# Own tokens normalised in the keys' stage and kept in device memory, instead of in a stage of their own

## The chip, the cores and the metric

The kernel runs on the 8 cores of one Trainium2 chip. Each core has five engines that run their own instruction streams and meet only at semaphores: TensorE (PE, matmuls), VectorE (DVE), ScalarE (ACT), GpSimd (POOL) and SyncE (SP, which here only issues DMAs). Cores 0 to 3 work on the first batch entry, cores 4 to 7 on the second; each core owns 2048 tokens of its sequence of 8192. No data passes between cores. The metric is the device time of the slowest core, in microseconds.

## The reference, cut to what matters

One layer, width 1024. Both token mixers and the gates read the same normalised input.

```python
z = rms_norm(x, norm1_g) @ w_in
u, v, c_q, c_kv, k_rope, gate_logits = jnp.split(z, cuts, axis=-1)
y_a = gmlp_branch(u, v, ...)            # u, v: gated mixer over chunks of 128 tokens
y_b = mla_branch(c_q, c_kv, k_rope, positions, ...)   # 8 heads, over all 8192 keys
gates = jax.nn.sigmoid(gate_logits).reshape(B, S, 2, D)
x = x + (gates[:, :, 0, :] * y_a + gates[:, :, 1, :] * y_b) @ w_out
x = x + conv_gated_mlp(x, norm2_g, w_up, conv_w, conv_b, w_down)
```

`rms_norm(x, g)` is `x * rsqrt(mean(x * x) + 1e-6) * g` over the 1024 channels, in fp32.

## The kernel before, in words

Activations are kept transposed: channels on the 128 partitions (8 groups `k` of them), tokens along the free dimension. All on-chip memory is one buffer `big`, cut up by hand (`Mem.alloc` and `free`; two tiles may use the same bytes in different stages). The order of the work on each engine is written out by hand, one function per engine (`sp_prog`, `pe_prog`, `act_prog`, `dve_prog`, `pool_prog`), and each engine works strictly in its order. `phase_end(e, n)` is a barrier: every engine waits until all have come to it. The stages:

1. Keys' stage (L396, L538, L1028, L1318, L1660): the sequence comes in 16 tiles of 512 tokens from `xkv`, which is ordered so that the core's own 2048 tokens are tiles 12 to 15, and the 128 tokens to the left and right of them (or others, at the ends of the sequence) are the first 256 of tile 11. GpSimd loads a tile as bf16 into one of four buffers `xb` (`load_x`, L1648), four tiles ahead. For each tile VectorE squares it (`x_squares`), TensorE sums (`x_sum`), and ScalarE makes the reciprocal root mean square, `rx[t % 2]` (`x_rstd`, L989). TensorE projects to the key/value rank (`ckv`) and the rotary part (`kr`); VectorE does `eps_term`, `k_norms(t-2)`, `x_squares(t+1)`, `c_mean(t)`, `kr_scale(t)`, `c_norm(t)` (writes `kvnT`) and `kr_rope(t)` (writes `Us`), in this order. SyncE copies the halves of `Us` crosswise (`Usw`) and fetches the next tables, and GpSimd adds them to `RT` (L1661) and issues the load of tile t + 4. TensorE also makes the keys' norms of the tile before (`norms_1` to `norms_3`).
2. Query-rank and query stage (from `cq(0)` and `cq_mean(0)`, L1353): the own tokens, still in `xb`, are projected to the query rank, in five pieces `CQ` of which the first has 2 tokens; each `cq(p)` from p = 2 waits for `cq_norm(p-1)`. The result `cqn` is then expanded to the queries `QN`, `QR`. Barrier 1.
3. Attention: 16 blocks (8 heads, 2 halves of the own tokens) of 64 key tiles. `QX` holds swapped copies of the queries' rope part, `KX` swapped copies of the keys. The keys and values of the next head are made during the second half of a head (`made_at`); SyncE swaps the keys into `KX` as they come. At its end GpSimd loads `wCb`, the weights of `u` and `v`. Barrier 2.
4. Norm stage (L441 to L445, L795 to L803, L1139 to L1153, L1459 to L1466, L1682 to L1691): the own and neighbouring tokens, 2304 in all, are loaded from `xq` in fp32 in five pieces `XT` (2 MB each, the last 1 MB) into two buffers `cxs`, squared by GpSimd (six groups) and ScalarE (two), summed by TensorE, and scaled by VectorE into `xnq` (bf16). Barrier 3.
5. Gated mixer (`v_chunk`, `u_tile`, `mix`): 18 chunks of 128 tokens, weights `wCb`, input `xnq`. Barrier 4.
6. Gates and branch outputs (L865 on; `xnq` again), output projection, second norm, convolutional MLP.

Of the kernel before, what the change touches and what calls it, by code (L numbers as in the profile page):

```python
# [26 lines left out]
XT = [(0, 512), (512, 512), (1024, 512), (1536, 512), (2048, 256)]  # L27
# [61 lines left out]
def build():  # L89
# [47 lines left out]
    wkv = k3(mem.alloc(2 * 2048, BF16, "kv"), 2)  # L137
# [53 lines left out]
    QR = mem.alloc(H * 1024, BF16, "QR", top=True).rearrange("p (h n) -> p h n", h=H)  # L191
# [27 lines left out]
    mem.free("QR", "B", "kv")  # L219

    xnq = k3(mem.alloc(8 * NXQ, BF16, "xnq"), 8)
    cxs = [None, None]
    csq = [None, None]
    clnv = [None, None]
    for i in range(2):
        cxs[i] = k3(mem.alloc(8 * 512, F32, "cxs"), 8)
        csq[i] = k3(mem.alloc(8 * 512, BF16, "cxs"), 8)
        clnv[i] = mem.alloc(512, F32, "cxs")
    mem.free("cxs")
    wsT = mem.alloc(1024, BF16, "c2")  # L230
    bsb = mem.alloc(1024, F32, "c2")
# [230 lines left out]
    def pe_prog(e):  # L462
# [332 lines left out]
        for pr in PAIRS:  # L795
            for i in pr:
                o, n = i % 2, XT[i][1]
                e.wait_ge(c_sqp, i + 1)
                e.wait_ge(c_sqa, i + 1)
                if i >= 2:  # L800
                    e.wait_ge(c_xn, i - 1)
                chain(e, PB[4 * o][:, 0:n], [(ones, csq[o][:, k, 0:n]) for k in range(8)]).then_inc(c_ss, 1)
        phase_end(e, 3)  # L803
# [62 lines left out]
        for f in range(8):  # L866
            w = w3b[f % 2]
            e.wait_ge(d_w3[f % 2], 64 * (f // 2 + 1))
            for j in range(5):
                d0, n, s0 = QTILES[j]  # L870
                cs = slice(d0, d0 + n)
                o = gi % 2
                if gi >= 2:
# [96 lines left out]
    def act_prog(e):  # L970
# [168 lines left out]
        for pr in PAIRS:  # L1139
            for i in pr:  # L1140
                o, n = i % 2, XT[i][1]
                e.wait_ge(d_cxs[o], 16 * (i // 2 + 1))
                if i >= 2:
                    e.wait_ge(c_ss, i - 1)
                act(csq[o][:, 2, 0:n], cxs[o][:, 2, 0:n], AF.Square)
                act(csq[o][:, 5, 0:n], cxs[o][:, 5, 0:n], AF.Square).then_inc(c_sqa, 1)
            for i in pr:
                o, n = i % 2, XT[i][1]
                e.wait_ge(c_ss, i + 1)
                act(clnv[o][:, 0:n], PB[4 * o][:, 0:n], AF.Ln, scale=1.0 / D, bias=epsc).then_inc(c_ln, 1)  # L1150
                e.wait_ge(c_ln, i + 1)
                act(PB[4 * o][:, 0:n], clnv[o][:, 0:n], AF.Exp, scale=-0.5).then_inc(c_rs, 1)
        phase_end(e, 3)  # L1153

# [70 lines left out]
    def dve_prog(e):  # L1225
# [232 lines left out]

        for i, (c0, n) in enumerate(XT):  # L1459
            o = i % 2  # L1460
            e.wait_ge(c_rs, i + 1)
            inst = None
            for k in range(8):
                inst = stt(xnq[:, k, c0:c0 + n], cxs[o][:, k, 0:n], col("n1g", k), PB[4 * o][:, 0:n])
            inst.then_inc(c_xn, 1)
        phase_end(e, 3)  # L1466

# [170 lines left out]
    def pool_prog(e):  # L1638
# [21 lines left out]
        for t in range(16):  # L1660
            e.wait_ge(a_U, t + 1)  # L1661
            e.wait_ge(d_sw[t % 2], 32 * (t // 2 + 1))
            tt(RT[:, t * 512:(t + 1) * 512], Us[t % 2], Usw[t % 2], ALU.add).then_inc(a_rt, 1)
            if t + NX < 16:
# [17 lines left out]
        for i, (c0, n) in enumerate(XT):  # L1682
            o = i % 2
            e.wait_ge(d_cxs[o], 16 * (i // 2 + 1))
            if i >= 2:
                e.wait_ge(c_ss, i - 1)
            inst = None
            for k in (0, 1, 3, 4, 6, 7):
                inst = tt(csq[o][:, k, 0:n], cxs[o][:, k, 0:n], cxs[o][:, k, 0:n], ALU.mult)
            inst.then_inc(c_sqp, 1)  # L1690
        phase_end(e, 3)  # L1691

        e.dma_start(out=wsT, in_=wsT_d, max_dma_last_dim=4096).then_inc(d_cst, 16)
# [196 lines left out]
```

## Time and profile before

| | us |
|---|---|
| median of 3 runs (lowest to highest) | 2911.7 (2907.69 to 2912.84) |
| the profiled execution | 2910.43 |
| its span, slowest core (core 6) | 2908.9 |
| spans of the eight cores | 2887.5 to 2908.9 |
| TensorE busy | 2542.1 (87%) |
| VectorE busy | 1964.6 (68%) |
| ScalarE busy | 1715.8 (59%) |
| GpSimd busy | 398.5 (14%) |

The profile is of one execution, on the slowest core. Busy time is an average over stages with different limits; the span is from the first to the last instruction. L321 is the helper that issues chains of matmuls, L972 that of ScalarE's activations, L1228 and L1237 those of VectorE's fused and plain two-input operations, L1640 that of GpSimd's, so that many operations share a line. KB in the DMA rows is what is written; a load that converts fp32 to bf16 reads twice that.

### The profile page before, as it was taken

What the parts mean: (1) busy time and instruction counts of PE and PEld (TensorE: products, weight loads), DVE (VectorE), ACT (ScalarE), POOL (GpSimd) and SP (SyncE); (2) the same over time, 40 slices, a digit from 0 to 9 for tenths busy, and PEclk for the clock granted to TensorE, in tenths of its full rate; (3) what the DMA queues carried; (4) which work ended last, traced back from release to release, by engine and by line L of the source; (5) the groups of instructions that cost most, each with busy time, mean ns of one, the idle gap of its engine ahead of it and who ended that gap; (6) DMA issues with size and microseconds to landing.
All of it is one profiled execution on the core that took longest, in us unless ns stands there. A gap on an engine that the chain in (4) does not pass through costs nothing.

```text
span 2908.9 us, 59463 instructions; the slowest of 8 cores (2887.5 to 2908.9 us)
## 1 busy us (share of the span) xinstructions
PE 2542.1 (87%) x19769; PEld 1236.8 (43%) x19901; DVE 1964.6 (68%) x1768; ACT 1715.8 (59%) x1923; POOL 398.5 (14%) x356
## 2 busy tenths in 40 slices
PE   4887668999999999999999999289499998999989
PEld 1433234453544546354454633034244444444434
DVE  4443477998999989899998989345111156744971
ACT  4555556898888889898898989122011113421430
POOL 1110230000000000000000000323232223421430
PEclk9999889999999999999999999689799999999999
DMA  9651121010000001000000130300543134665655
GB/s 197 127 111 33 24 64 30 5 28 1 22 11 13 20 4 27 3 22 11 13 20 3 27 61 1 130 11 1 87 39 34 15 102 51 73 104 94 72 70 118
DMA packets 134143, 136.92 MB, mean 47 GB/s; under 512 B 42720, under 2 KB 105312, under 8 KB 133472
## 3 DMA queue, kind: packets, MB, share of 16 engines
q0 software_dynamic: 91200, 69.51, 17.8%
q1 hardware_dynamic: 42656, 63.59, 8.0%
q8 instruction: 179, 2.93, 0.4%
q14 instruction: 108, 0.88, 0.1%
HBM read 161.67 MB, written 8.39 MB: 58 GB/s over the span
## 4 chain that ended last, share of the span: by engine, by line
PE 74%; DVE 8%; issue 6%; ACT 5%; DMA 4%; POOL 2%; DVEq 0%; ACTq 0%; POOLq 0%; SPq 0%
PE psum L321 28%; PE psum L692 8%; PE psum L696 6%; PE psum L694 6%; PE psum L719 6%; PE psum L710 6%; ACT big L972 5%; PE psum L963 5%; DVE big L1237 4%; DVE big L1228 3%; DMA big<-wup 2%; PE psum L737 1%; PE psum L749 1%; POOL big L1640 1%; DMA big<-xq 1%
## 5 line engine op out<-in xcount | busy, mean ns | idle before, releaser
L972 ACT ACTIVATE big<-psum,big 128x1024 bf16<-128x1024 f32 (+2 forms) x1171 | 1264.8, 1097 | 428.8 <-PE psum L321 299.9
L1237 DVE TENSOR_TENSOR big<-big 128x2048 f32<-128x2048 bf16 (+6 forms) x589 | 1239.1, 2108 | 112.1 <-ACT big L972 74.5
L321 PE MATMUL psum<-big 128*128 128x512 bf16 (+4 forms) x5539 | 1065.9, 344 | 269.8 <-ACT big L972 77.3
L321 PEld LDWEIGHTS psum<-big 128*128 128x128 bf16 x5657 | 469.2, 99 | 815.5 <-issue 357.1
L972 ACT ACTIVATE big<-psum 128x512 bf16<-128x512 f32 (+5 forms) x506 | 309.1, 641 | 455.8 <-PE psum L321 409.1
L1228 DVE SCALAR_TENSOR_TENSOR big<-psum,big 128x1023 f32<-128x1023 f32 (+6 forms) x438 | 354.2, 835 | 122.8 <-PE psum L321 76.4
L692 PE MATMUL psum<-big 64*128 64x512 bf16 x1024 | 383.5, 375 | 54.9 <-ACT big L972 27.7
L693 PE MATMUL psum<-big 64*128 64x512 bf16 x1024 | 388.8, 380 | 0.0
L695 PE MATMUL psum<-big 64*128 64x512 bf16 x1024 | 385.0, 376 | 0.0
L697 PE MATMUL psum<-big 64*128 64x512 bf16 x1024 | 385.0, 376 | 0.0
L696 PE MATMUL psum<-big 64*128 64x512 bf16 x1024 | 384.2, 375 | 0.0
L694 PE MATMUL psum<-big 64*128 64x512 bf16 x1024 | 383.7, 375 | 0.0
L1237 DVE TENSOR_TENSOR big<-psum,big 128x512 f32<-128x512 f32 (+3 forms) x174 | 98.9, 601 | 414.3 <-ACT big L972 233.9
L710 PE MATMUL psum<-big 64*128 64x512 bf16 x1024 | 302.8, 376 | 7.8 <-ACT big L972 7.4
L719 PE MATMUL psum<-big 64*128 64x512 bf16 x1024 | 302.9, 376 | 0.5 <-PE psum L711 0.5
L711 PE MATMUL psum<-big 64*128 64x512 bf16 x1024 | 303.2, 376 | 0.0
L720 PE MATMUL psum<-big 64*128 64x512 bf16 x1024 | 303.1, 376 | 0.0
L1640 POOL TENSOR_TENSOR big<-big 128x512 bf16<-128x512 f32 (+3 forms) x156 | 175.0, 1135 | 794.0 <-DMA big<-big 303.4
L972 ACT ACTIVATE big<-big 128x512 f32<-128x512 f32 (+6 forms) x212 | 158.5, 761 | 144.4 <-DVE big L1237 53.6
L692 PEld LDWEIGHTS psum<-big 64*128 64x128 bf16 x1024 | 95.2, 93 | 285.8 <-issue 258.9
L1646 POOL DMA_DIRECT2D big<-wC x8 | 4.3, 570 | 1257.9 <-PE psum L752 1257.9
L963 PE MATMUL psum<-big 128*128 128x512 bf16 x658 | 146.7, 379 | 0.7
(96 smaller groups left out, 2084.4 us busy)
## 6 DMA issues: line engine op xcount, KB each, us to landing
big<-wup POOLq DMA_DIRECT2D x44, 512.0 KB, 6.2
big<-big SPq DMA_DIRECT2D x288, 64.0 KB, 2.0
big<-xkv POOLq DMA_DIRECT2D x16, 1024.0 KB, 10.0
big<-xq SPq DMA_DIRECT2D x8, 2048.0 KB, 13.2
big<-wdn POOLq DMA_DIRECT2D x16, 704.0 KB, 9.4
big<-big SPq DMA_DIRECT2D x80, 128.0 KB, 2.4
out<-big SPq DMA_DIRECT2D x16, 512.0 KB, 8.0
big<-wC POOLq DMA_DIRECT2D x8, 512.0 KB, 18.5
```

Of the source, the lines that this page charges most:

```text
L321: inst = e.matmul(out, lhsT=l, rhs=rh, start=(i == 0), stop=(i == len(pairs) - 1))
L692: e.matmul(sa, lhsT=RT[LO, ks], rhs=QR[LO, h, qx], start=True, stop=False, skip_group_check=True)
L693: e.matmul(sb, lhsT=RT[HI, ks], rhs=QR[HI, h, qx], start=True, stop=False, skip_group_check=True)
L694: e.matmul(sa, lhsT=KT[LO, ks], rhs=QN[LO, h, qa], start=False, stop=False, skip_group_check=True)
L695: e.matmul(sb, lhsT=KT[HI, ks], rhs=QN[HI, h, qb], start=False, stop=False, skip_group_check=True)
L696: e.matmul(sa, lhsT=KX[LO, ks], rhs=QX[LO, h, qx], start=False, stop=True, skip_group_check=True).then_inc(p_sa, 1)
L697: e.matmul(sb, lhsT=KX[HI, ks], rhs=QX[HI, h, qx], start=False, stop=True, skip_group_check=True).then_inc(p_s, 1)
L710: e.matmul(PB[4], lhsT=VV[LO, ks], rhs=Pb[n % NP][LO, 0:512], start=first, stop=False, skip_group_check=True).then_inc(p_v1a, 1)
L719: e.matmul(PB[5], lhsT=VV[LO, ks], rhs=Pb[n % NP][LO, 512:1024], start=False, stop=last, skip_group_check=True).then_inc(p_v2a, 1)
L972: return e.activation(out=out, in_=in_, func=func, **kw)
L1228: return e.scalar_tensor_tensor(out=out, in0=in0, scalar=scalar, in1=in1, op0=op0, op1=op1)
L1237: return e.tensor_tensor(out=out, in0=in0, in1=in1, op=op)
```

## The change

The norm stage and its barrier go. Two fp32 buffers `xf` (2 groups of channels x 512 tokens) and two bf16 buffers `xo` of the same shape lie in the room of `cqn`, which isn't written yet. There are 20 pairs m: five pieces `XT`, now with the neighbours (256 tokens, tile 11) first, four pairs of channel groups each. During tile step t, 12 to 15, VectorE does the four pairs of tile t - 1, `x_norm`, between its other operations, with that tile's `rx`; the last four follow the loop. GpSimd loads the pairs, SyncE writes each to `xs` in device memory (`spill`). VectorE then waits until all are written. ScalarE's `x_rstd(t)` waits for the pairs that still use its buffer. In the last head SyncE loads the pieces into `xnt[0]` (room of `QR`, heads 0 to 3), `xnt[1]` (of `QX`), `xnh` and `xnt[2]` (room of `wkv`), and after the barrier `xnt[3]`. `xn(k, c0, n)` picks the right one, and the mixer and the gates read through it.

```diff
-XT = [(0, 512), (512, 512), (1024, 512), (1536, 512), (2048, 256)]
+XT = [(2048, 256), (0, 512), (512, 512), (1024, 512), (1536, 512)]
...
+    xs = nc.dram_tensor("xs", [5, 128, 4096], BF16, kind="Internal").ap()
...
+    xf = [k3(cqn[:, i * 2048:(i + 1) * 2048].bitcast(F32), 2) for i in range(2)]
+    xo = [cqn[:, 4096 + i * 1024:5120 + i * 1024] for i in range(2)]
...
+    xnt = [k3(a, 8) for a in (qr_[:, 0:4096], qx_[:, 0:4096], xn2, mem.alloc(4096, BF16, "xn"))]
+    xnh = k3(qr_[:, 4096:6144], 8)
+    wsT = qr_[:, 6144:7168]
+    bsb = qx_[:, 4096:6144].bitcast(F32)
...
# SyncE
+        def spill(m):
+            i = m // 4
+            n = XT[i][1]
+            e.wait_ge(a_xn, m + 1)
+            e.dma_start(out=xs[i][:, 2 * (m % 4) * n:2 * (m % 4 + 1) * n], in_=xo[m % 2][:, 0:2 * n]).then_inc(d_xs[m % 2], 16)
+
         for t in range(16):
+            if t >= 12:
+                spill(4 * (t - 12))
+                spill(4 * (t - 12) + 1)
             e.wait_ge(a_U, t + 1)
...
             if t + 2 < 16:
                 table(t + 2)
+            if t >= 12:
+                spill(4 * (t - 12) + 2)
+                spill(4 * (t - 12) + 3)
...
+        for m in range(16, 20):
+            spill(m)
...
+        e.wait_ge(p_s, 128 * (H - 1))
+        e.wait_ge(d_xs[0], 160)
+        e.wait_ge(d_xs[1], 160)
+        e.dma_start(out=xnt[0], in_=xs[1].rearrange("p (k n) -> p k n", k=8)).then_inc(d_xn[0], 16)
+        e.dma_start(out=xnt[1], in_=xs[2].rearrange("p (k n) -> p k n", k=8)).then_inc(d_xn[1], 16)
+        e.dma_start(out=xnh, in_=xs[0][:, 0:2048].rearrange("p (k n) -> p k n", k=8)).then_inc(d_xn[4], 16)
+        e.dma_start(out=bsb, in_=bs_d.partition_broadcast(128)).then_inc(d_csp, 16)
+        e.wait_ge(k_mm, 16 * H)
+        e.wait_ge(w_mm, 16 * H)
+        e.dma_start(out=xnt[2], in_=xs[3].rearrange("p (k n) -> p k n", k=8)).then_inc(d_xn[2], 16)
         e.wait_ge(s_phase, 8)
-        for i, (c0, n) in enumerate(XT):
...
+        e.dma_start(out=xnt[3], in_=xs[4].rearrange("p (k n) -> p k n", k=8)).then_inc(d_xn[3], 16)
# TensorE, gated mixer
+            e.wait_ge(d_xn[CH[ci][1]], 16)
...
# ScalarE, x_rstd
+            if t >= 13:
+                e.wait_ge(a_xn, 4 * (t - 12))
             act(rx[t % 2], lnx, AF.Exp, scale=-0.5).then_inc(a_rx, 1)
...
# VectorE
+        def x_norm(m):
+            i = m // 4
+            n = XT[i][1]
+            e.wait_ge(d_xf[m % 2], 16 * (m // 2 + 1))
+            if m >= 2:
+                e.wait_ge(d_xs[m % 2], 16 * (m // 2))
+            inst = None
+            for kk in range(2):
+                inst = stt(xo[m % 2][:, kk * n:(kk + 1) * n], xf[m % 2][:, kk, 0:n], col("n1g", 2 * (m % 4) + kk), rx[(11 + i) % 2][:, 0:n])
+            inst.then_inc(a_xn, 1)
...
             if t + 1 < 16:
                 x_squares(t + 1)
+            if t >= 12:
+                x_norm(4 * (t - 12))
             c_mean(t)
+            if t >= 12:
+                x_norm(4 * (t - 12) + 1)
             kr_scale(t)
             c_norm(t)
+            if t >= 12:
+                x_norm(4 * (t - 12) + 2)
             kr_rope(t)
+            if t >= 12:
+                x_norm(4 * (t - 12) + 3)
         k_norms(14)
+        for m in range(16, 20):
+            x_norm(m)
+        e.wait_ge(d_xs[0], 160)
+        e.wait_ge(d_xs[1], 160)
...
# GpSimd
+        def load_xf(m):
+            c0, n = XT[m // 4]
+            if m >= 2:
+                e.wait_ge(a_xn, m - 1)
+            e.dma_start(out=xf[m % 2][:, :, 0:n], in_=xq3[:, 2 * (m % 4):2 * (m % 4) + 2, c0:c0 + n]).then_inc(d_xf[m % 2], 16)
...
         for t in range(16):
+            if t >= 12:
+                load_xf(4 * (t - 12) + 2)
+                load_xf(4 * (t - 12) + 3)
             e.wait_ge(a_U, t + 1)
...
                 load_x(t + NX)
+            if t >= 11:
+                load_xf(4 * (t - 11))
+                load_xf(4 * (t - 11) + 1)
+        load_xf(18)
+        load_xf(19)
...
+        e.wait_ge(p_s, 128 * (H - 1))
+        e.dma_start(out=wsT, in_=wsT_d, max_dma_last_dim=4096).then_inc(d_cst, 16)
```

Some of the mixer's and gates' scratch tiles (`vsq`, `mt`, `gA`, `gB`, `gm1`) move into the rooms of `QR` and `QX`.

## Rows read from the trace of the kernel before

**Rows 1.** Windows: us, busy by engine with counts, PE clock, DMA share, GB/s.

```profile
1831.00:1896.00 65.00, 14.50 (x36) 4.83 (x38) 21.95 (x33) 10.47 (x18) 27.55 (x30) 0.55 0.44 145
1831.00:1833.00 2.00, 0.00 (x0) 0.00 (x0) 0.53 (x1) 0.00 (x0) 0.00 (x0) 0.50 0.00 0
```

**Rows 2.** Chain of waits, around the norm stage: start, us, what.

```profile
1830.30 1.22 DVE big L1237
1831.65 11.86 DMA big<-xq
...
1880.39 5.37 DVE big L1228 x8
...
1901.54 4.43 PE psum L321 x10
```

**Rows 3.** Timeline, VectorE, keys' stage: start, us, line, operands, idle before.

```profile
214.64 0.69 DVE L1228 SCALAR_TENSOR_TENSOR big<-psum,big 128x512 f32<-128x512 f32 x1 [1.52 <-PE psum L321]
...
218.35 0.74 DVE L1228 SCALAR_TENSOR_TENSOR big<-big 128x512 f32<-128x512 f32 x1
...
243.67 0.69 DVE L1228 SCALAR_TENSOR_TENSOR big<-psum,big 128x512 f32<-128x512 f32 x1 [2.71 <-PE psum L321]
...
246.06 1.40 DVE L1228 SCALAR_TENSOR_TENSOR big<-psum,big 128x512 bf16<-128x512 f32 x2
247.38 0.74 DVE L1228 SCALAR_TENSOR_TENSOR big<-big 128x512 f32<-128x512 f32 x1
...
258.04 0.69 DVE L1228 SCALAR_TENSOR_TENSOR big<-psum,big 128x512 f32<-128x512 f32 x1 [4.63 <-PE psum L321]
...
277.94 0.16 DVE L1228 SCALAR_TENSOR_TENSOR big<-psum,big 128x2 f32<-128x2 f32 x1 [12.87 <-PE psum L321]
```

**Rows 4.** Timeline, GpSimd, keys' stage.

```profile
210.92 0.74 POOL L1649 DMA_DIRECT2D big<-xkv  x1
222.86 1.26 POOL L1640 TENSOR_TENSOR big<-big 128x512 bf16<-128x512 f32 x1 [11.21 <-DMA big<-big]
...
251.29 1.27 POOL L1640 TENSOR_TENSOR big<-big 128x512 bf16<-128x512 f32 x1 [13.44 <-DMA big<-big]
```

**Rows 5.** DMA issues of 205 to 215 us: KB each, us to landing.

```profile
big<-xkv POOLq DMA_DIRECT2D x1, 1024.0 KB, 11.1
```

**Rows 6.** DMA issues of 1886 to 1905 us.

```profile
big<-xq SPq DMA_DIRECT2D x1, 1024.0 KB, 5.2
big<-bs SPq DMA_DIRECT2D x1, 512.0 KB, 3.9
big<-wsT POOLq DMA_DIRECT2D x1, 256.0 KB, 4.8
```

**Rows 7.** DMA issues of the whole span.

```profile
big<-wup POOLq DMA_DIRECT2D x44, 512.0 KB, 6.2
...
out<-big SPq DMA_DIRECT2D x16, 512.0 KB, 8.0
```

**Rows 8.** Lines by form, VectorE, 1850 to 1905 us.

```profile
L1228 DVE SCALAR_TENSOR_TENSOR big<-big,psum 128x512 bf16<-128x512 f32 x32 | 21.4, 742 | 40.0 <-ACT psum L972 40.0
L1228 DVE SCALAR_TENSOR_TENSOR big<-big,psum 128x256 bf16<-128x256 f32 x8 | 3.2, 476 | 5.1 <-ACT psum L972 5.1
```

**Rows 9.** Windows in the keys' and the query-rank stage.

```profile
237.00:251.00 14.00, 11.18 (x83) 5.49 (x83) 6.80 (x11) 8.00 (x15) 0.85 (x1) 1.00 0.14 31
278.00:280.00 2.00, 0.00 (x0) 0.00 (x0) 0.95 (x7) 1.59 (x5) 0.00 (x0) 1.00 0.00 0
282.00:284.00 2.00, 2.00 (x6) 0.74 (x5) 0.00 (x0) 0.00 (x0) 0.00 (x0) 0.50 0.00 0
```

**Rows 10.** Timeline, TensorE, query-rank stage.

```profile
272.29 5.39 PE L321 MATMUL psum<-big 128*128 128x512 bf16 x26
...
306.42 8.70 PE L321 MATMUL psum<-big 128*128 128x512 bf16 x26 [4.98 <-DVE big L1228]
```

**Rows 11.** Tile wC: ns min/median/max, first and last start.

```profile
L1646 POOL DMA_DIRECT2D big<-wC x8: 548/572/592, 1675.3 to 1679.0; - x8
```

More of the change, by code:

```diff
@@ L136, in build @@
     lnsc = mem.alloc(1, F32)
-    wkv = k3(mem.alloc(2 * 2048, BF16, "kv"), 2)
+    wkv = mem.alloc(2 * 2048, BF16, "wkv")
+    xn2 = wkv
+    wkv = k3(wkv, 2)
     kvnT = mem.alloc(2 * S, BF16, "kvn")
@@ L190, in build @@
     QN = mem.alloc(H * NQ, BF16, "QN", top=True).rearrange("p (h n) -> p h n", h=H)
-    QR = mem.alloc(H * 1024, BF16, "QR", top=True).rearrange("p (h n) -> p h n", h=H)
+    QR = mem.alloc(H * 1024, BF16, "QR", top=True)
+    qr_ = QR
+    QR = QR.rearrange("p (h n) -> p h n", h=H)
     OT = QN
@@ L198, in build @@
     mem.free("wuq", "cqn", "tab", "sl")
-    QX = mem.alloc(H * 1024, BF16, "QR").rearrange("p (h n) -> p h n", h=H)
+    QX = mem.alloc(H * 1024, BF16, "QR")
+    qx_ = QX
+    QX = QX.rearrange("p (h n) -> p h n", h=H)
     KT = mem.alloc(S, BF16, "B")
@@ L218, in build @@
     hinv = KX[:, 7264:7296].bitcast(F32)
[L219 to L231, printed above, removed]
+    mem.free("B", "kv")
+    xnt = [k3(a, 8) for a in (qr_[:, 0:4096], qx_[:, 0:4096], xn2, mem.alloc(4096, BF16, "xn"))]
+    xnh = k3(qr_[:, 4096:6144], 8)
+    wsT = qr_[:, 6144:7168]
+    bsb = qx_[:, 4096:6144].bitcast(F32)
     Bc = mem.alloc(1024, F32, "c2")
@@ L237, in build @@
     vln = [mem.alloc(1024, BF16, "c2") for _ in range(4)]
-    vsq = [mem.alloc(1024, BF16, "c2") for _ in range(2)]
+    vsq = [qr_[:, 7168:8192], qx_[:, 6144:7168]]
     vst = [mem.alloc(28, F32, "c2") for _ in range(2)]
-    mt = [mem.alloc(512, F32, "c2") for _ in range(2)]
+    mt = [qx_[:, 7168:8192].bitcast(F32), mem.alloc(512, F32, "c2")]
     mem.free("c2", "kvn")
-    gA = [mem.alloc(512, F32, "c3", top=True) for _ in range(2)]
-    gB = [mem.alloc(512, F32, "c3", top=True) for _ in range(2)]
-    gm1 = [mem.alloc(512, F32, "c3", top=True) for _ in range(2)]
+    gA = [qr_[:, 6144 + i * 1024:7168 + i * 1024].bitcast(F32) for i in range(2)]
+    gB = [qx_[:, 4096 + i * 1024:5120 + i * 1024].bitcast(F32) for i in range(2)]
+    gm1 = [qx_[:, 6144 + i * 1024:7168 + i * 1024].bitcast(F32) for i in range(2)]
     gm2 = [mem.alloc(512, F32, "c3", top=True) for _ in range(2)]
@@ L250, in build @@
     w3b = [[k3(mem.alloc(8 * 128, BF16, "w3"), 8) for _ in range(4)] for _ in range(2)]
-    mem.free("w3", "c3", "QN", "yT", "xnq")
+    mem.free("w3", "c3", "QN", "yT", "xn", "QR", "wkv")
     hT += [k3(mem.alloc(8 * n, F32, "hT"), 8) for n in (512, 512, 512, 2)]
@@ L275, in build @@
     d_tq = sem("d_tq")
-    d_cxs = [sem("d_cxs%d" % i) for i in range(2)]
+    d_xf = [sem("d_xf%d" % i) for i in range(2)]
+    d_xs = [sem("d_xs%d" % i) for i in range(2)]
+    d_xn = [sem("d_xn%d" % i) for i in range(5)]
+    a_xn = sem("a_xn")
     d_h = [sem("d_h%d" % i) for i in range(5)]
@@ L348, in build, with xn @@
     SEGS = [(i, n) for i, (_, n, _) in enumerate(QTILES)]
+    def xn(k, c0, n):
+        return xnt[c0 // 512][:, k, c0 % 512:c0 % 512 + n] if c0 < TQ else xnh[:, k, c0 - TQ:c0 - TQ + n]
     NBLK = 2 * H
-    PAIRS = [(0, 1), (2, 3), (4,)]
     CQ = (4, 0, 1, 2, 3)
@@ L792, in pe_prog @@
         phase_end(e, 2)
[L795 to L803, printed above, removed]
         e.wait_ge(d_wC, 128)
@@ L808, in u_tile @@
             d0, n, s0 = QTILES[j]
+            e.wait_ge(d_xn[j], 16)
             for f in range(8):
@@ L812, in u_tile @@
                     e.wait_ge(u_act, i - 1)
-                chain(e, PB[4 + f % 2][:, 0:n], [(wCb[:, k, f * 128:(f + 1) * 128], xnq[:, k, s0:s0 + n]) for k in range(8)]).then_inc(u_mm, 1)
+                chain(e, PB[4 + f % 2][:, 0:n], [(wCb[:, k, f * 128:(f + 1) * 128], xn(k, s0, n)) for k in range(8)]).then_inc(u_mm, 1)
         def v_chunk(ci):
@@ L819, in v_chunk @@
                 e.wait_ge(g_act, ci - 1)
+            e.wait_ge(d_xn[CH[ci][1]], 16)
             inst = None
             for half in range(2):
-                inst = chain(e, PB[b + half], [(xnq[:, k, c0:c0 + 128], wCb[:, k, 1024 + half * 512:1536 + half * 512]) for k in range(8)])
+                inst = chain(e, PB[b + half], [(xn(k, c0, 128), wCb[:, k, 1024 + half * 512:1536 + half * 512]) for k in range(8)])
             inst.then_inc(g_mm, 1)
@@ L861, in pe_prog @@
         inst.then_inc(x_mm, 1)
-        phase_end(e, 4)
+        phase_end(e, 3)
         gi = 0
@@ L875, in pe_prog @@
                 chain(e, PB[4 * o][:, 0:n], [(w[0][:, k, :], yT[:, k, cs]) for k in range(8)])
-                chain(e, PB[4 * o + 1][:, 0:n], [(w[1][:, k, :], xnq[:, k, s0:s0 + n]) for k in range(8)])
+                chain(e, PB[4 * o + 1][:, 0:n], [(w[1][:, k, :], xn(k, s0, n)) for k in range(8)])
                 chain(e, PB[4 * o + 2][:, 0:n], [(w[2][:, k, :], OT[:, k, cs]) for k in range(8)])
-                chain(e, PB[4 * o + 3][:, 0:n], [(w[3][:, k, :], xnq[:, k, s0:s0 + n]) for k in range(8)]).then_inc(m_mm, 1)
+                chain(e, PB[4 * o + 3][:, 0:n], [(w[3][:, k, :], xn(k, s0, n)) for k in range(8)]).then_inc(m_mm, 1)
                 gi += 1
@@ L1137, in act_prog @@
         phase_end(e, 2)
[L1139 to L1153, printed above, removed]
         for j in range(5):
@@ L1167, in act_prog @@
                 act(uT[:, f, 0:n], PB[4 + f % 2][:, 0:n], AF.Gelu_apprx_tanh).then_inc(u_act, 1)
-        phase_end(e, 4)
+        phase_end(e, 3)
         gi = 0
@@ L1457, in dve_prog @@
         phase_end(e, 2)
[L1459 to L1466, printed above, removed]
         e.memset(mhalf, -0.5).then_inc(v_const, 1)
@@ L1541, in dve_prog @@
             tt(yT[:, :, 2048 + side], ht[:, :, side], uT[:, :, side], ALU.mult).then_inc(x_t, 1)
-        phase_end(e, 4)
+        phase_end(e, 3)
         gi = 0
@@ L1679, in pool_prog @@
         wload(wCb, wC_d[:, 0:2048], 8, d_wC)
+        e.wait_ge(p_s, 128 * (H - 1))
+        e.dma_start(out=wsT, in_=wsT_d, max_dma_last_dim=4096).then_inc(d_cst, 16)
         phase_end(e, 2)
[L1682 to L1693, printed above, removed]
         e.wait_ge(v_const, 2)
@@ L1709, in pool_prog @@
             v_pow(j + 1)
-        phase_end(e, 4)
+        phase_end(e, 3)
         def load_w3(f):
```

6 lines of the change are left out of this document (removed).

## The prediction

> **What bounds the kernel now.** The kernel is a row of stages, and a stage that stands alone in time is worth its whole length. I read the windows by stage first. In the norm stage every engine is idle most of the time: TensorE is busy 14.5 of 65 us, GpSimd, the busiest, 27.6, and the DMA engines 44% [rows 1]. The chain of waits says what it consists of: the attention stage's last VectorE operation ends at 1831.5, then a DMA of `xq` is waited for, later come squares, sums and scalings, and the first matmul of the next stage starts at 1901.54 [rows 2]. So 1901.54 - 1831.65 = 69.9 us hang on this stage alone.
>
> The change moves that work to the keys' stage, so I read next the VectorE timeline of its last tile steps. A step is 258.04 - 243.67 = 14.4 us from one `c_mean` to the next [rows 3], of which VectorE is busy about half (6.8 of 14 us [rows 9]). It looks as if there were room. But VectorE works in order, and each pair of steps in it is a link of the step's own chain: from `c_mean` at 243.67 to the end of `kr_rope` at 248.12 are 4.45 us [rows 3]. Anything that VectorE waits for inside delays the tile.
>
> **The change part by part.**
>
> *Removed: the norm stage*, 69.9 us, its barrier included. What comes next is the first chunk of the gated mixer, whose weights were issued at 1675 to 1679 [rows 11]; it now also waits for `d_xn[0]`. That load is issued by SyncE when its last swap of head 7 is done and the last head has begun, about where GpSimd's `wC` loads pass the same counters, so some 150 us ahead of use [rows 11]. The first three loads, `bs` and `wsT` cost nothing: the last head covers them. The fourth, 1 MB behind the barrier, is wanted by chunk 12, dozens of us into the mixer. The mixer's first ten matmuls take 443 ns each, at the slow clock, after the norm stage [rows 2]; the clock at 1831 to 1833 is 0.50 too [rows 1], so this start-up is paid as before and nothing is booked for it.
>
> *Added on VectorE*: 40 products in 20 pairs. In the norm stage eight of 128x512 took 5.37 us, 0.67 each [rows 2]; the 256-wide ones took 3.2/8 = 0.40 [rows 8]. A pair is 1.35 us, in the first step 0.8.
>
> *Added waits, the real cost.* There are two buffers `xf`. GpSimd issues load m when pair m-2 is done, and a step has four pairs. So within a step pairs 2 and 3 can't be preloaded: pair 2 must wait for one whole round (pair 0 ends, issue, landing). And the next step's first two loads stand in GpSimd's program behind the add of `RT`, which waits for `kr_rope` and its swap through SyncE. That add starts 222.86 - 219.09 = 3.8 us after `kr_rope` in one step and 251.29 - 248.12 = 3.2 in another [rows 3, 4], and takes 1.3; I take 3.5 + 1.3.
>
> The landing time L of a load of 512 KB isn't in the trace. Nearest rows: `wsT` reads the same 512 KB on the same queue (it is written as half) in 4.8 us; SyncE's `bs`, 512 KB, lands in 3.9; 1 MB of `xq` in 5.2 [rows 6]; `wup`, which reads 1 MB, in 6.2 [rows 7]; the last `xkv`, which reads 2 MB, in 11.1 [rows 5]. I take 4.8, with ends 3.9 and 11.1. For the half-sized loads of the first step I take 3.9. A semaphore with its issue is 0.3 us before, 0.1 after a landing: estimates from the small gaps of the rows.
>
> Step 12. Load 0 is issued behind the last `xkv` load at 210.92 + 0.74 = 211.7 [rows 4]. That load lands at 222.0 [rows 5]; 256 KB at its rate (2 MB in 11.1 us) are 1.4 more: pair 0 can start at 223.4, where VectorE would be ready at 213. `c_mean` moves from 214.64 to 224.2 (+9.5). Load 2 is issued at 224.5 and lands at 228.4; pair 2 and `kr_rope` end at 229.9 (before: 219.09).
>
> Here a rule of the Trainium skill speaks against the change (DMA: Bandwidth & Descriptors, "Issuing engines are not separate DMA queues"): transfers of all issuers run on the same 16 DMA engines and interleave, so the new loads and spills also share with the swaps. Without it load 0 would land near 216 and the sum would be some 7 us better; with it, as summed here. The 11.1 us of [rows 5] agree with it.
>
> Step 13. 229.9 + 3.5 + 1.3 + 0.1 + 4.8 = 239.6; pair 4 ends at 240.9 (call such an end E).
>
> A step from E on. Load of pair 2 of the step lands at 0.3 + 4.8 = 5.1, pair 2 ends at 6.55, `kr_rope` at 7.3, the `RT` add at 7.3 + 4.8 = 12.1, next load lands at 17.0, next pair ends at 18.5. A step takes 18.5 instead of 14.4. VectorE's own work between (the rest of the pairs, `eps_term`, `k_norms`, `x_squares`) ends near 14 and hides in it, as do the spills: SyncE waits for a pair that VectorE does before the `kr_rope` whose swap stands next in SyncE's program. ScalarE's `x_rstd` now waits for pair 3, which ends 1.7 us after `kr_rope`; it started later than that before. So E = 240.9, 259.4, 277.9, and `c_mean` of step 15 moves from 258.04 to 277.9: +19.9.
>
> The end. After E = 277.9 the pairs of tile 15 follow without other work to hide them: pair 16 ends at +18.5, load 18 lands at 18.5 + 0.3 + 4.8 = 23.6, pairs 18 and 19 end at 26.5, and VectorE waits until the last spill is written. A spill of 256 KB is bounded by 3.9 (`bs` [rows 6]) and 8.0 us (`out`, 512 KB to memory [rows 7]); with 3.9, `cq_mean(0)` runs at +30.7 = 308.6, where it ran at 277.94 [rows 3]. So +30.7 us at the one point through which the rest must pass.
>
> *Clock.* TensorE then stands still before the second rank projection. There 26 matmuls took 5.39 us at first and 8.70 later [rows 10], and after 2 us without a matmul the clock is 0.50 [rows 9]. At 443 ns they would be 11.5. Three such chains follow: between 0 and about 9 us more; I take 4.
>
> Sum: -69.9 + 30.7 + 4 = -35.2 us, on the profiled execution's 2910.4 (span 2908.9 and 1.5 around it): 2875.2. The median of the runs shown, 2911.7, is 1.3 above it: **2876**.
>
> **The rivals.**
>
> *B, the loads are quick.* L = 3.9 as for `bs` and no clock term. Nine landings stand in a row (loads 2, 4, 6, 8, 10, 12, 14, 16, 18), so 9 x 0.9 = 8 less, and 4: 2864. For it: the DMA engines are 14% busy in these steps [rows 9]. Against: software issue, and eight cores that load at once.
>
> *C, the clock falls in the steps.* From the end of `c_norm` (247.46) to the next `c_mean` (258.04) are 10.6 us [rows 3], about 80% of them TensorE (11.2 of 14 us [rows 9]). At half clock they are 19; `c_norm` ends near E + 4.2, so a step is 23.2 instead of 18.5: three times 4.7, and the rank projections at their worst, 5 more: 2896. For it: the 0.50 after short rests [rows 9]. Against: TensorE would still be 60% busy. The Trainium skill has this as a rule (TensorE: Matmul & The Clock Gate, "HAM oscillation — how this bites in real kernels"): a loop whose waits return every round starts each round cold; by it C is what happens. The clock of 1.00 in today's steps [rows 9] doesn't test it.
>
> *D, slower than before.* One mechanism: the landing in the loop pair, load, pair. With L = 11.1, as the last `xkv` had, nine landings cost 9 x 6.3 = 57 more: 2933. It decides from L = 4.8 + 35/9 = 8.7 us. For it: spills, swaps and table copies run beside the loads, and `out` took 8.0 for 512 KB [rows 7]. Against: `wup` reads double in 6.2.
>
> *E, it doesn't do what it says*: the mixer starts late because a load in the last head is late or the barrier is waited for anyway. A load of 1 MB costs at most 8 us if issued at the barrier: 2884. The 150 us of lead speak against it.
>
> **How the numbers follow.** Forecast 50%, B 17%, C 21%, D 10%, E 2%. The range goes from just below B to above C and stops short of D: 2861 to 2906, with about 2 in 10 outside, D and the far edges of B and C. No change means within 0.2% (5.8 us), about what a measurement of this kernel can tell. All but D are faster: 90%. Of D's tenth 2 are within, 8 slower.
>
> **What would show it.** The norm stage's rows are gone and the first mixer matmul starts within 1 us of the barrier. In the keys' stage, `c_mean` of step 12 starts near 224, step spacing is near 18.5, VectorE's long idles stand before the new products and are ended by a DMA of `xq`; `cq_mean(0)` runs near 309. Landing of the 512 KB loads: 4.8. If the spacing is above 22 with PE clock below 1.00, C; if the landing is above 8, D; if it is under 4, B. The forecast is wrong if the keys' stage grows by less than 22 or more than 50 us, or if the attention stage changes by more than 5.

## The result, and the profile after

The changed kernel takes 0.9885 of the time before, 95% interval 0.9859 to 0.991: on 2910.6 us that is 2877 us, 33.5 us less. (Two of its four executions had the cores of one die at a lower clock, 3197 and 3233 us; they are left out here.) The profiled execution took 2873.45 us, spans 2855.6 to 2871.9, slowest core 5.

| stage, mean over the 8 cores, us | before | after | |
|---|---|---|---|
| start to `cq_mean(0)` (keys' stage) | 278.4 | 311.4 | +33.0 |
| `cq_mean(0)` to barrier 2 (queries, attention) | 1552.6 | 1553.6 | +1.0 |
| barrier 2 to the end of the mixer | 218.0 | 150.4 | -67.6 |
| rest | 847.3 | 849.9 | +2.6 |
| span | 2896.3 | 2865.3 | -31.0 |

Two stages moved, one up and one down. Inside the keys' stage, start of `c_mean(t)` for the last four steps (in VectorE's timeline the only fused product of 128x512 that reads PSUM and writes fp32), and of `cq_mean(0)`, as means over the cores:

| | c_mean(12) | (13) | (14) | (15) | cq_mean(0) |
|---|---|---|---|---|---|
| before | 215.6 | 230.0 | 244.6 | 259.0 | 278.4 |
| predicted (for core 6) | 224.2 | 240.9 | 259.4 | 277.9 | 308.6 |
| after | 222.5 | 241.4 | 262.1 | 280.5 | 311.4 |

VectorE's timeline shows what stands in those steps. These lines of after answer to [rows 3]; columns as there, L1234 is the fused product, `big<-big` a pair of `x_norm` (x2), a pair and `kr_rope` (x3), these and the next pair (x5), or two pairs of the last tile (x4):

```profile
221.98 0.88 DVE L1234 SCALAR_TENSOR_TENSOR big<-big 128x256 bf16<-128x256 f32 x2 [7.96 <-DMA big<-xq]
222.78 0.68 DVE L1234 SCALAR_TENSOR_TENSOR big<-psum,big 128x512 f32<-128x512 f32 x1
...
242.64 1.41 DVE L1234 SCALAR_TENSOR_TENSOR big<-big 128x512 bf16<-128x512 f32 x2 [6.84 <-DMA big<-xq]
243.97 0.69 DVE L1234 SCALAR_TENSOR_TENSOR big<-psum,big 128x512 f32<-128x512 f32 x1
...
251.02 2.08 DVE L1234 SCALAR_TENSOR_TENSOR big<-big 128x512 bf16<-128x512 f32 x3 [3.13 <-DMA big<-xq]
...
265.10 1.41 DVE L1234 SCALAR_TENSOR_TENSOR big<-big 128x512 bf16<-128x512 f32 x2 [5.43 <-DMA big<-xq]
...
273.69 3.58 DVE L1234 SCALAR_TENSOR_TENSOR big<-big 128x512 bf16<-128x512 f32 x5 [3.34 <-DMA big<-xq]
...
285.04 1.41 DVE L1234 SCALAR_TENSOR_TENSOR big<-big 128x512 bf16<-128x512 f32 x2 [5.70 <-DMA big<-xq]
...
292.48 2.08 DVE L1234 SCALAR_TENSOR_TENSOR big<-big 128x512 bf16<-128x512 f32 x3 [2.00 <-DMA big<-xq]
...
303.44 2.79 DVE L1234 SCALAR_TENSOR_TENSOR big<-big 128x512 bf16<-128x512 f32 x4 [6.70 <-DMA big<-xq]
...
316.83 0.16 DVE L1234 SCALAR_TENSOR_TENSOR big<-psum,big 128x2 f32<-128x2 f32 x1 [2.68 <-DMA xs<-big]
```

The number in brackets is idle time of VectorE. In each of the steps 13 to 15 there are two idle stretches of 2 to 7 us, both ended by a DMA of `xq`: ahead of the first pair (242.64, 265.10, 285.04) and ahead of the third (251.02, 273.69, 292.48). `c_mean` follows a pair at once; where it waited for TensorE before, it doesn't any more. GpSimd, answering to [rows 4]:

```profile
211.68 1.47 POOL L1676 DMA_DIRECT2D big<-xq  x2
...
233.69 3.23 POOL L1661 TENSOR_TENSOR big<-big 128x512 bf16<-128x512 f32 x1 [8.16 <-DMA big<-big]
236.87 1.44 POOL L1676 DMA_DIRECT2D big<-xq  x2
244.61 0.72 POOL L1676 DMA_DIRECT2D big<-xq  x1 [6.30 <-DVE big L1234]
```

The two loads for the next step go out (236.87) only when the `RT` add (L1661) is done, and the third (244.61) when the step's first pair is. The chain of waits from 215 to 320 us runs through exactly these; one step of it (start, us, what):

```profile
257.47 7.46 DMA big<-xq
...
265.77 0.75 DVE big L1234
...
267.07 6.46 DMA big<-xq
...
274.36 1.42 DVE big L1234 x2
...
276.46 2.48 DMA big<-big
279.08 0.50 POOL big L1661
...
280.29 4.59 DMA big<-xq
```

That is the load of the first pair, the pair, the load of the third, that pair with `kr_rope`, the swap, the add, and the next load. Over the 105 us, 56.5% of this chain are loads of `xq`, 11.0% swaps, 12.9% fused products of VectorE and 1.8% matmuls. DMA issues from 226 to 314 us, KB each and median us to landing:

```profile
big<-xq POOLq DMA_DIRECT2D x16, 512.0 KB, 5.9
xs<-big SPq DMA_DIRECT2D x15, 256.0 KB, 3.6
big<-big SPq DMA_DIRECT2D x8, 128.0 KB, 2.3
```

The other side of the account is the barrier: pieces of the chain of waits, answering to [rows 2], and the windows around it (us, busy of the five engines, PE clock, DMA share, GB/s):

```profile
1869.19 1.23 DVE big L1243
1870.82 9.34 PE psum L326 x34
```

```profile
1870.00:1872.00 2.00, 1.18 (x3) 0.43 (x4) 0.48 (x2) 0.00 (x0) 0.00 (x0) 0.50 0.27 33
1872.00:1874.00 2.00, 2.00 (x6) 0.73 (x5) 0.00 (x0) 0.00 (x0) 0.00 (x0) 0.50 0.85 352
```

Between the last VectorE operation of the attention stage and the mixer's first matmul 0.4 us are left (1869.19 + 1.23 to 1870.82). The clock there is 0.50, and the ten matmuls after the norm stage took 443 ns each [rows 2], so this start-up is slow in both.

### The profile page after: what moved, and what is told of

Read it like the earlier page. It is cut to its first block, busy times and chain, and to the rows that moved or that the text cites. A ratio compares the mean times of both kernels' runs of the same rounds, so it can differ in the third digit from the quotient of the medians.

```text
span 2871.9 us, 59559 instructions; the slowest of 8 cores (2855.6 to 2871.9 us)
## 1 busy us (share of the span) xinstructions
PE 2539.7 (88%) x19861; PEld 1230.6 (43%) x19861; DVE 1958.0 (68%) x1768; ACT 1705.1 (59%) x1903; POOL 386.7 (13%) x346
## 4 chain that ended last, share of the span: by engine, by line
PE 74%; DVE 8%; DMA 6%; issue 5%; ACT 5%; POOL 1%; POOLq 0%; DVEq 0%; SPq 0%; ACTq 0%
PE psum L326 28%; PE psum L720 8%; PE psum L724 6%; PE psum L722 6%; PE psum L747 6%; PE psum L738 6%; PE psum L983 5%; ACT big L992 5%; DVE big L1243 5%; DVE big L1234 3%; DMA big<-xq 2%; DMA big<-wup 1%; PE psum L765 1%; PE psum L777 1%; DMA big<-big 1%
## 5 line engine op out<-in xcount | busy, mean ns | idle before, releaser
L326 PEld LDWEIGHTS psum<-big 128*128 128x128 bf16 x5617 | 462.9, 99 | 776.8 <-issue 316.9
L720 PE MATMUL psum<-big 64*128 64x512 bf16 x1024 | 383.5, 375 | 57.2 <-ACT big L992 30.7
L1234 DVE SCALAR_TENSOR_TENSOR big<-psum,big 128x1023 f32<-128x1023 f32 (+6 forms) x438 | 354.2, 835 | 98.1 <-PE psum L326 50.9
L1661 POOL TENSOR_TENSOR big<-big 128x512 bf16<-128x512 f32 (+4 forms) x126 | 149.1, 1192 | 734.4 <-DMA big<-big 283.8
```

What stands on the lines that cost most here:

```text
L326: inst = e.matmul(out, lhsT=l, rhs=rh, start=(i == 0), stop=(i == len(pairs) - 1))
L720: e.matmul(sa, lhsT=RT[LO, ks], rhs=QR[LO, h, qx], start=True, stop=False, skip_group_check=True)
L1234: return e.scalar_tensor_tensor(out=out, in0=in0, scalar=scalar, in1=in1, op0=op0, op1=op1)
```

## The experiments

Times are given as the ratio to the kernel before, measured beside them: 2910.8 us for e1 to e4, 2908.7 for e5 to e8, 2915.3 for e9. "Growth" is the mean over the cores of `cq_mean(0)` less 278.4; it is 33.0 in the changed kernel.

**e4_removal_alone.** Only the removal: the tokens go to `xs` unnormalised.

```diff
 # SyncE, spill(m), for the first pair of each piece
+                e.dma_start(out=xs[i][:, 0:8 * n]..., in_=k3(xb[(12 + i) % 4], 8)[:, :, 0:n]).then_inc(d_xs[i % 2], 16)
 # x_norm, load_xf and the wait of x_rstd for pairs left out
```

> The own tokens are written to xs by SyncE straight from xb, without being normalised: the products, their loads and their waits are left out, so the mixer and the gates get tokens that aren't normalised. The norm stage is gone and the reads in the last head stay. If removal is worth what its rows said: the keys' stage is within 2 us of the kernel before and the time is 69.9 less, 2838 to 2845, so the changed kernel's remaining 33 to 36 us all lie in the keys' stage. Rival (part of the gain is lost later, in the attention stage or at the mixer's start): 2848 or more.

Ratio 0.9774 (0.9759 to 0.9788), 2845 us, 66 less; the slowest spans differ by 2908.9 - 2838.3 = 70.6. Growth 1.2, `c_mean` steps of 14.4, 14.7, 14.4 as before, and 1552.7 us from `cq_mean(0)` to barrier 2. From barrier 2 to the end of the mixer it takes 151.2 us as a mean, 66.8 less than before; the 69.9 of [rows 2] were those of the slowest core. So the removal is worth about what its rows said, the writes and reads of `xs` cost next to nothing, and of 33.0 us growth 31.8 come with the pairs and their loads. Against this run the changed kernel is 32 us slower (0.9885 to 0.9774).

**e1_own_from_xb.** The own tiles' pairs read the bf16 tile that still lies in `xb`, and their loads are left out.

```diff
-            e.wait_ge(d_xf[m % 2], 16 * (m // 2 + 1))
+            if m < 4:
+                e.wait_ge(d_xf[m % 2], 16 * (m // 2 + 1))
...
+                src = xf[m % 2][:, kk, 0:n] if m < 4 else k3(xb[(11 + i) % NX], 8)[:, 2 * (m % 4) + kk, :]
```

> The pairs of the four own tiles (4 to 19) take their input from the bf16 tile that still lies in xb; only the four pairs of the neighbours are loaded. VectorE's products, the spills and the reads in the last head stay. Loop theory (the keys' stage grew by a chain of landings and by the link over the RT add): the step of 20 to 22.5 us falls to 15 to 15.5, c_mean of step 12 stays near 223, cq_mean(0) runs at 289 to 295 instead of 308 to 317, and the time is 2854 to 2864. Rival (VectorE's own 24 us of added products and TensorE's lower clock are the growth): steps stay at 19 or more and the time within 5 us of the changed kernel's 2877.

Ratio 0.9819 (0.9803 to 0.9836), 2858 us. Growth 10.3; steps 16.1, 14.5, 14.5. VectorE, slowest core (4):

```profile
222.55 0.88 DVE L1234 SCALAR_TENSOR_TENSOR big<-big 128x256 bf16<-128x256 f32 x2 [9.54 <-DMA big<-xq]
...
237.72 1.40 DVE L1234 SCALAR_TENSOR_TENSOR big<-big 128x512 bf16<-128x512 bf16 x2
...
268.38 0.69 DVE L1234 SCALAR_TENSOR_TENSOR big<-psum,big 128x512 f32<-128x512 f32 x1 [2.83 <-PE psum L326]
...
288.95 0.16 DVE L1234 SCALAR_TENSOR_TENSOR big<-psum,big 128x2 f32<-128x2 f32 x1 [2.71 <-DMA xs<-big]
```

The same 40 products in the same places (a pair is 1.40 us), and a step is back at 14.5, with TensorE ending the idle before `c_mean` again. VectorE's own work fits into the idle time it had; the rival, that this work is the growth, falls. Its other half, the lower clock, this run doesn't test: from 239.4 to 268.4 us the clock of e1 is 1.00, so it came back together with the shorter steps. That the clock isn't what held the changed kernel is read from its chain of waits, with 1.8% of matmuls in it. What stays is the first wait, 9.54 us at 222.55, behind the last `xkv` load.

**e3_loads_doubled.** Each load has another of the same bytes ahead of it on its queue, and the pair waits for both.

```diff
+            e.dma_start(out=dup[m]..., in_=xq3[:, 2 * (m % 4):2 * (m % 4) + 2, c0:c0 + n]).then_inc(d_xf[m % 2], 16)
             e.dma_start(out=xf[m % 2][:, :, 0:n], in_=xq3[...]).then_inc(d_xf[m % 2], 16)
```

> Each of the 20 loads is preceded on its queue by a second transfer of the same bytes from xq into a scratch area of device memory, which is waited for with it. Loop theory: nine landings in a row each become 1.5 to 3.5 us longer, cq_mean(0) 14 to 30 us later, time 2891 to 2907. Rival (the loads are mostly hidden, VectorE's work sets the step): less than 5 us.

2918.1 and 2921.1 us, 0.25% and 0.35% slower than before. Growth 73.8, so 40.8 more than the changed kernel; steps 25.0, 30.2, 26.5. The expected range, 14 to 30, was too low. The DMA issues (226 to 350 us) say why:

```profile
dup<-xq POOLq DMA_DIRECT2D x16, 512.0 KB, 7.9
big<-xq POOLq DMA_DIRECT2D x16, 512.0 KB, 8.9
xs<-big SPq DMA_DIRECT2D x15, 256.0 KB, 6.0
```

The load lands 8.9 us after its issue, which itself is 0.7 later: 9.6 against 5.9, 3.7 us more per landing (not 1.5 to 3.5), and spills take 6.0 instead of 3.6. Nine times 3.7 are 33 of the 40.8; the rest isn't assigned. This is rival D at work. An estimate on the line through these two points: the change stops paying at a landing, issue included, near 9 us (5.9 + 3.7 x 33.5/40.8).

**e2_load_before_add.** On GpSimd, the first load of the next step moves ahead of the `RT` add.

```diff
                 load_xf(4 * (t - 12) + 3)
+                load_xf(4 * (t - 11))
             e.wait_ge(a_U, t + 1)
```

> Only the order on GpSimd: the load of a step's first pair is issued ahead of the RT add of the step before, the load of its second pair stays behind it. Loop theory: pair 4k is no longer late, but pair 5 still comes some 7 us after the add; a step is 3 to 4 us shorter, cq_mean(0) runs 8 to 12 earlier than in the changed kernel, time 2865 to 2870. Rival (VectorE's work and the clock): no change, 2877. Second rival (only the landing time counts, not its place): no change either, and the idle time moves from one pair to the next.

Ratio 0.9887 (0.9868 to 0.9905): no gain, against my expectation. Growth 33.4. The steps are 16.5, 20.2, 19.6 and the end 32.1 (changed kernel: 18.9, 20.7, 18.3 and 30.9). The idle ahead of a step's first pair shrinks to 1 us and is ended by `xs<-big`, and one of 1 to 4 us appears ahead of the second. Core 3:

```profile
259.32 1.58 DVE L1234 SCALAR_TENSOR_TENSOR big<-big 128x512 bf16<-128x512 f32 x2 [0.76 <-DMA xs<-big]
...
265.19 1.42 DVE L1234 SCALAR_TENSOR_TENSOR big<-big 128x512 bf16<-128x512 f32 x2 [3.57 <-DMA big<-xq]
```

That is what the second rival said: the wait moves to the next pair. A spill is now waited for as well, for 5.32 us ahead of pair 16 (297.48), and the swaps land in 5.7 us (median) instead of 2.3.

**e7_fourth_pair_before_rope.** This was to free both loads.

```diff
+            if t >= 12:
+                x_norm(4 * (t - 12) + 3)
             kr_rope(t)
-            if t >= 12:
-                x_norm(4 * (t - 12) + 3)
 # GpSimd: both load_xf(4 * (t - 11)) and + 1 ahead of the wait for a_U
```

> The fp32 loads as in the changed kernel, but the fourth pair of a step is done ahead of kr_rope, and both first loads of the next step are issued ahead of the RT add. It tests why the run with one load ahead of the add gained nothing: if its second load, still behind the add, took the place of the first as what is late, this one frees both: steps of about 18 us instead of 20 to 22.5, cq_mean(0) at 300 to 304 instead of 311, time 2865 to 2871. Rival (the spill of pair m-2, which stands behind the swap and the tables in SyncE's program, is what VectorE then waits for): the idle ahead of pair 4k is ended by xs, cq_mean(0) at 308 or later, no gain.

2876.4 and 2879.9 us: no gain. Growth 36.7. VectorE and SyncE, core 3:

```profile
240.96 1.41 DVE L1234 SCALAR_TENSOR_TENSOR big<-big 128x512 bf16<-128x512 f32 x2 [2.65 <-DMA xs<-big]
...
263.02 1.42 DVE L1234 SCALAR_TENSOR_TENSOR big<-big 128x512 bf16<-128x512 f32 x2 [5.55 <-DMA xs<-big]
...
282.10 1.81 DVE L1234 SCALAR_TENSOR_TENSOR big<-big 128x512 bf16<-128x512 f32 x2 [5.28 <-DMA xs<-big]
...
304.16 2.86 DVE L1234 SCALAR_TENSOR_TENSOR big<-big 128x512 bf16<-128x512 f32 x4 [6.77 <-DMA xs<-big]
```

```profile
254.01 0.50 SPq L417 DMA_DIRECT2D big<-big  x1
254.56 0.58 SPq L418 DMA_DIRECT2D big<-big  x1
255.23 2.41 SPq L400 DMA_DIRECT2D big<-big  x4
257.74 9.01 SPq L406 DMA_DIRECT2D xs<-big  x4
```

The rival that I had written down holds: the first pair of each step now waits for a spill. It writes into the buffer of two pairs back, and that one's spill stands in SyncE's program behind the swap (254.01, 254.56) and four table copies (255.23 to 257.7). Steps 14 and 15 have no table copies, and their waits are no shorter (5.28 and 6.77 us): there the spill goes out right behind the swap and takes 5.4 and 5.9 us to land. In the changed kernel this wait is there too, hidden behind the later load: on core 5 such a spill landed at 261.75 and the load at 264.94.

**e9_spills_before_swap.** This is e7 with all four spills of a step ahead of the swap.

```diff
-                spill(4 * (t - 12))
-                spill(4 * (t - 12) + 1)
+                for q in range(4):
+                    spill(4 * (t - 12) + q)
             e.wait_ge(a_U, t + 1)
 # and the two spills behind the tables go
```

> As e7_fourth_pair_before_rope, and SyncE issues all four spills of a step ahead of the swap and the tables. If after the loads it is the place of the spills on SyncE that VectorE waits for: no idle ahead of pair 4k ended by xs, steps of 17.5 to 19 us instead of 20 to 22, cq_mean(0) at 300 to 306 instead of 315, time 2864 to 2871. If the landing times alone set the step (a load and a spill in turn for each pair): cq_mean(0) at 311 or later and no gain on 2877.

Ratio 0.9865 (0.9841 to 0.9889), 0.2% better than the changed kernel and inside its interval; 2864 to 2871 us were expected and 2872.7 to 2878.0 measured. Growth 31.6. The steps did fall, to 16.2, 17.0, 19.6, and `c_mean(15)` starts at 276.2 instead of 280.5; but the end takes 33.8 instead of 30.9. Issues of core 5 from 226 to 314 us:

```profile
big<-xq POOLq DMA_DIRECT2D x16, 512.0 KB, 6.2
xs<-big SPq DMA_DIRECT2D x16, 256.0 KB, 3.9
big<-big SPq DMA_DIRECT2D x8, 128.0 KB, 6.5
```

```profile
300.35 1.35 POOL L1658 TENSOR_TENSOR big<-big 128x512 bf16<-128x512 f32 x1 [7.60 <-DMA big<-big]
```

A swap (128 KB) landed in 2.3 us, and now takes 6.5; what differs is that the loads that were behind it are in flight beside it. The `RT` add waits for it (7.6 us of idle at 300.35), and the loads of the third and fourth pair stand behind that add: pair 16 is done at 297.8, and load 18 goes out at 301.64. What one order takes from the loads it gives to the swap. This is the rule of the Trainium skill that was weighed ahead (DMA: Bandwidth & Descriptors, "Issuing engines are not separate DMA queues": DMAs from all issuers run on the same engines and interleave); the 2.3 and 6.5 us agree with it.

**e5_no_loads_in_loop** and **e6_four_output_buffers.** As e1, and the neighbours' tokens are loaded in one DMA at step 9; e6 also has four output buffers instead of two.

```diff
+    xf = k3(cqn[:, 0:4096].bitcast(F32), 8)
...
+            if t == 9:
+                load_nb()   # e.dma_start(out=xf, in_=xq3[:, :, 2048:2304])
 # e6
+    xo = [cqn[:, 4096 + i * 512:4608 + i * 512] for i in range(4)] + [cqn[:, i * 1024:1024 + i * 1024] for i in range(4)]
```

> As the run whose own tiles came from xb, and the neighbours' 1 MB in fp32 is loaded in one DMA at tile step 9 into the 8 KB of xf, so no load stands in the loop at all. If the first wait (step 12, behind the last xkv load) was the larger half of the 10 us by which that run's keys' stage still grew: c_mean of step 12 near 215, cq_mean(0) at 279 to 283, time 2845 to 2851. Rival (the added products and the waits for spills are the rest of the growth): c_mean of step 12 is early, but cq_mean(0) stays at 286 or later, and the time within 4 us of 2858.

> As e5_no_loads_in_loop, with four output buffers in the room of xf once the neighbours are done (the pairs then wait for the spill four pairs back, not two). If the waits for spills at the end of the stage cost something: cq_mean(0) 1 to 4 us earlier than in e5, time 2843 to 2849, the best of all. If they are hidden by TensorE's chain to the rank projection: no difference to e5.

e5: ratio 0.9795 (0.9778 to 0.9812), 2849.1 us; growth 4.4; `c_mean(12)` at 215.8. e6: 0.9785 (0.9768 to 0.9802), 2846.2 us; growth 0.3, steps 14.4, 14.5, 14.5, against 14.4, 14.7, 14.4 before. So the first wait was 6 of the 10 us that e1 still grew by, and the waits for spills the other 4. The end of the stage in e6, core 4:

```profile
266.76 0.63 DVE L1240 TENSOR_SCALAR big<-psum 128x8 f32<-128x8 f32 x4
267.31 2.73 DVE L1235 SCALAR_TENSOR_TENSOR big<-big 128x512 bf16<-128x512 bf16 x4
...
279.58 0.16 DVE L1235 SCALAR_TENSOR_TENSOR big<-psum,big 128x2 f32<-128x2 f32 x1 [5.26 <-PE psum L327]
```

`cq_mean(0)` waits for TensorE again (5.26 us), as in [rows 3]. This is the best of the kernels that compute the layer, 29 us faster than the changed one (0.9885 to 0.9785), and by the ratio it keeps the gain of the removal: e4 has 0.9774, and the intervals overlap. The mean of its spans is 6.7 us above that of e4, though (2839.8 to 2833.1), although its keys' stage isn't longer: in the profiled executions of e1, e5 and e6 the part behind the mixer took 854 to 856 us, in all others 846 to 851. No run here says why. Its price is that the own tokens are rounded to bf16 before they are normalised.

**e8_reads_at_barrier.** All reads of `xs` behind barrier 2.

> All reads of xs, and bs, are issued after the barrier instead of in the last head. Nothing else moves. If their cover is what makes them free: the mixer's first matmul starts 5 to 9 us after the barrier, and barrier to gates takes 155 to 160 us instead of 150.1; time 2882 to 2887. Rival (the mixer's start is held by something else anyway): no change. The attention stage's length tells whether 3.5 MB read beside it cost anything there: expected 0.

Ratio 0.9901 (0.9882 to 0.992), 2879.9 us. Barrier to the end of the mixer 155.9 instead of 150.4. The chain of waits:

```profile
1869.96 6.63 DMA big<-xs
1876.59 0.14 issue
1876.72 16.34 PE psum L326 x64
```

The cover of the last head is worth 5.5 us in that stage (the ratio alone doesn't separate this kernel from the changed one), and nothing in the attention stage gets faster without the reads (1554.4 us against 1553.6).

## Why the prediction was right

The forecast was 2876, the ratio gives 2877, and the change went the way forecast. The main mechanism, the chain of loads and swaps, is the measured one; that the number is met so closely is luck in part, as terms were off in opposite directions. By its steps:

- *Removal, 69.9 us.* 69.5 on core 5 (219.6 to 150.1 from barrier to the mixer's end), 67.6 as a mean: the norm stage of four cores had taken 3 to 4 us less than that of the slowest, which was read. e4 confirms it.
- *Nothing for the reads and the attention stage.* 1.0 us; e8 shows the cover at work.
- *First wait, +9.5.* c_mean(12) came 6.9 later as a mean (215.6 to 222.5). Loads 0 and 1 landed 10.2 us after their issues at 211.7 and 212.4, where I had put 11.7.
- *A step of 18.5 us with two landings of 4.8 in its chain.* The mechanism holds link by link: pair 0, load of pair 2, `kr_rope`, swap, add, load. The landing was mis-sized: on core 5 the eight 512 KB loads of the row of nine took 5.6, 6.2, 7.5, 6.5, 4.6, 5.3, 4.2 and 4.9 us, a mean of 5.6. Core 5 was 1.4 us ahead of the forecast at `c_mean(12)` and 8.2 behind it at `cq_mean(0)`. Of these 9.6 us, 8 x 0.8 = 6.4 are the landings, and another 3.5 are one link: in step 12 the add started 5.1 us after `kr_rope` and took 3.2, where 3.5 and 1.3 stood. Over the cores the growth is 33.0 instead of 30.7. The steps were forecast at 16.7, 18.5 and 18.5 and took 18.9, 20.7 and 18.3.
- *"As do the spills."* True for the time, but not for the reason given. The forecast looked only at whether a spill holds up the swap; that the first pair of a step waits for the spill of two pairs back stands nowhere in it. That wait was hidden only because the loads came later still. e7 and e9 found the second chain behind the first. Moving the loads on the strength of the forecast gained nothing (e2, e7).
- *The end, +10.8 more.* 30.9 us from `c_mean(15)` to `cq_mean(0)`, forecast 30.7.
- *Clock, +4.* This step failed. The three chains of the rank projection took 7.56, 8.28 and 8.62 us after, 7.67, 8.72 and 8.70 before; nothing was lost. Their clock was 0.79, 0.72 and 0.69 after and had been 0.78, 0.68 and 0.68 before: the low clock for which 4 us were booked was already in the time before, and the 0.50 at 282 to 284 us [rows 9] lies inside the first of these chains. As means over the cores the span fell by 31.0 us where the sum said 35.2: the removal gave 2.3 less, the keys' stage cost 2.3 more, everything else 3.6 more, and the clock 4 less. The time of the slowest core fell by 33.5.
- *Rival C.* The clock did fall in the steps:

```profile
224.00:243.00 19.00, 13.41 (x86) 6.12 (x86) 8.49 (x16) 8.13 (x15) 5.49 (x5) 0.86 0.51 133
243.00:265.00 22.00, 14.48 (x86) 6.38 (x86) 12.56 (x19) 8.57 (x15) 4.09 (x5) 0.77 0.73 165
265.00:285.00 20.00, 13.50 (x86) 6.18 (x86) 9.99 (x18) 8.58 (x15) 4.09 (x5) 0.83 0.58 170
```

It is 0.86, 0.77 and 0.83, where it was 1.00 [rows 9], and it costs nothing, since VectorE's long idle stretches in these steps are ended by DMAs of `xq` and not by TensorE. The Trainium skill's rule (TensorE: Matmul & The Clock Gate, "HAM oscillation — how this bites in real kernels"), that a loop with waits starts each round cold, shows in these rows; the time that C drew from it doesn't, as TensorE's chain isn't the last to end. (The terms of C add up to 2895, not 2896.)
- *Rival D* is real but elsewhere: e3 reached it with loads that land in 8.9 us. *B* would have needed landings of 3.9, and *E* a late mixer; it started 0.4 us behind the attention stage.

## What to carry to other kernels

Work that is moved into a stage with idle engines costs what its waits cost, not its busy time. Here 26 us of products (16 pairs of 1.40, 4 of 0.87) were free: e6 does them all with a growth of 0.3. Of the 33.0 us, 22.7 went when the own tiles' loads did (e1), which passed through two buffers and waited for earlier pairs; 5.9 with the first load, behind that of a tile (e5); and 4.1 with the waits for spills (e6). Before a load is moved in a program, look for what else the waiting instruction will wait for; three reorderings of the same transfers (e2, e7, e9) each shifted the wait to another of them, and of what was tried only taking the loads away helped, by using data that was still on the chip. Sum a chain of landings with the landing time of a busy stage: here it was 5.6 where the nearest row, from another stage, said 4.8.

## What of the hardware was not expected

A small DMA beside large ones: the swap's 128 KB landed in 2.3 us with the loads elsewhere, in 5.7 (e2), 5.4 (e7) and 6.5 us (e9) with loads in flight. And GpSimd's `RT` add, 1.25 us alone, took 3.23 us at 233.69 in the changed kernel, while VectorE ran `x_squares` from 233.51 to 235.79; in e9 the pairs that ran beside an add took 2.42 us instead of 1.41. The Trainium skill has a rule for it (SBUF — State Buffer, "Who interferes with whom": a VectorE operation with two SBUF inputs contends with a GpSimd operation that reads SBUF), and these rows agree with it. In the changed kernel's chain on core 5 this happened once and cost at most 2 us (3.23 - 1.25).
